# Second expert stage over whole rows: gate, up and down in turn through one region of 11.5 MB

## The chip, the core and the metric

The kernel runs on one core of one Trainium2 chip. The metric is the device time of one launch in microseconds, median of the runs. All data is fp32.

## The reference

Two transformer blocks in sequence over 256 tokens of width 1024. The first: modulation from a condition vector, sliding-window attention beside spatial gating, and a mixture of 32 experts of width 512. The second: two layers with a convolution and gated linear attention mixer; layer 0 ends in a dense SwiGLU, layer 1 in the mixture of 8 experts of width 2816, which the change touches:

```python
def _moe_swiglu(u, w_router, w_gate, w_up, w_down):
    xt = u.reshape(n_tok, dm)                                  # 256 x 1024
    logits = jnp.dot(xt, w_router)                             # 8 experts
    top_logits, top_idx = lax.top_k(logits, TOP_K)             # 2 of 8
    top_w = jax.nn.softmax(top_logits, axis=-1)
    ...
    h = jax.nn.silu(lax.ragged_dot(xs, w_gate, group_sizes)) * lax.ragged_dot(xs, w_up, group_sizes)
    ys = lax.ragged_dot(h, w_down, group_sizes) * top_w.reshape(-1)[order][:, None]
    out = jax.ops.segment_sum(ys, tok, num_segments=n_tok)
```

`w_gate` and `w_up` are 8 x 1024 x 2816, `w_down` is 8 x 2816 x 1024. Its output is gated, added to the scaled residual, and layer-normed into the kernel's output.

## The kernel before

One program for each engine, written out by hand with semaphores. SP issues nearly all weight loads, in the order of their use, into `ring`, six slots of 2 MB (16 KB per partition) in SBUF. `Ring` counts the loads: load number i goes to slot i mod 6 and waits until load i - 6 has been used (`ring_free`). The stages follow each other on TensorE (PE): first block, its experts (300 to 775 us), mixer of layer 0, dense SwiGLU, mixer of layer 1, and from about 1375 us the second expert stage, `second_experts`. VectorE (DVE) reads a flag there: when each expert has at most 80 tokens, `second_slots` runs on all engines (this is what runs here), otherwise `second_all`, which takes all tokens through every expert.

In `second_slots` an expert's tokens are gathered into 80 slots by a matmul with a 0/1 matrix (`dispatch`: `h_tok` by `pick` gives `xT`, 1024 rows by 80 slots). The expert's matmuls hold 64 columns of weights and stream the 80 slots; two halves `c` fill the 128 rows of PSUM. The result `y`, transposed in banks 4 and 5, is scaled into `yT` by DVE (L1388), turned back by PE (`turned`), copied to `y_slot` (L1364), spread to the tokens by the matmul with `pickT` (`combine_`), and added to `x` by DVE (L1260). These steps, with the turning of the weighted pick matrix (`weights_turned`), are the side work. `side_full` and `side_free` count its nine operations an expert, `SIDE2` gives each its PSUM bank.

The width 2816 is cut into five units of 512 columns and a tail of 256. The order on PE for a unit (`unit`, in an inner loop of five): gate by rows (for each of the 8 blocks k of the input, all four tiles f) into bank 6; up by tiles (for each f, all k) in two halves into banks 7 and 3; down into banks 4 and 5, which are cleared by a DVE memset (L1392, and once ahead of the stage at L1174) and then only added to. Side work of the expert before stands around the tail. ScalarE (ACT) applies SiLU to bank 6 into `silu_g` (L696), DVE multiplies by up into `hid` (L1358).

The units' weights have fixed places in slots of the ring. SP loads a unit with twelve DMAs of 512 KB (L425 gate, L429 up, L433 down): gate in four pieces of two k each, whose releases (`unit_free`) come piece by piece; up in four DMAs, all behind one release, when PE has used the whole of up; down in four pieces of 128 rows. Gate and up are read in rows of 512 columns (2 KB), the tail's in rows of 256 columns (1 KB), down in whole rows of 1024 columns (4 KB). The tail has places of its own and one DMA each of 1 MB (L438, L440, L442). The unit of the first expert and its tail are loaded while the mixer of layer 1 runs, as ring slots come free.

PE's matmuls are all recorded at L1628, transposes at L1636.

## Time and profile before

| | before |
|---|---|
| median of 3 runs | 2123.36 us |
| lowest, highest | 2122.05, 2128.01 us |
| span of the profiled execution | 2122.7 us |
| TensorE matmul busy | 1999.8 us (94%) |
| VectorE busy | 568.9 us (27%) |
| ScalarE busy | 201.7 us (10%) |
| HBM read | 653.76 MB |
| chain that ended last, by engine | PE 81%, DMA 11%, DVE 4%, SP's queue 2% |

The profile is of one execution; its span runs from the first to the last instruction. The busy share is a mean over stages that have different limits, so the stage is read by itself. Weight loads (PEld) run beside the matmuls. "Idle before" is the time for which the engine stood still ahead of an instruction, with what ended it behind the arrow; "issue" is a gap for which the profile shows no event. A matmul call in fp32 leaves two records. The chain is followed back from the last instruction, at each step to what released it. The queue named `q1` carries SP's loads; `q8` and `q14` carry the engines' programs.

### The profile page before, as it was taken

The page shows a single profiled execution, that of the slowest core. Times are in us where ns is not written, and L with a number is a line of the kernel's source. Part 1 is how long each engine was busy: PE and PEld are TensorE (multiplying, and loading weights), DVE is VectorE, ACT ScalarE, POOL GpSimd, SP SyncE. Part 2 cuts the span into 40 slices and gives each one's busy share as a digit, 9 for nine tenths or more (in the row PEclk, how much of TensorE's full clock was granted, in tenths as well). Part 3 has the DMA queues.
Part 4 walks back from the last instruction along what each step waited for, and adds up shares of the span by engine and source line. Part 5 has one row for each costly group of instructions (what it writes and reads, how often), then busy time and mean ns, then how long its engine had stood idle before and what let it go on. Part 6 is the DMA issues. An engine that isn't in the chain of part 4 may idle for free.

```text
span 2122.7 us, 68259 instructions
## 1 busy us (share of the span) xinstructions
PE 1999.8 (94%) x31257; PEld 1605.4 (76%) x31257; DVE 568.9 (27%) x1312; ACT 201.7 (10%) x332; POOL 19.2 (1%) x69
## 2 busy tenths in 40 slices
PE   6999989999999989999999999889899999989996
PEld 4777567778777757748767577589898999989895
DVE  4203342222223241263323523411011110101104
ACT  2112020000000001000000110110101101010100
POOL 1000000000000000000000000000000000000000
PEclk9999999999999999999999999899999999999998
DMA  9797659999999995327667533099999999999992
GB/s 352 233 359 289 238 204 377 422 424 420 421 422 425 421 380 218 120 85 293 221 219 281 194 119 119 20 368 372 395 380 395 382 380 395 383 394 370 388 389 91
DMA packets 245814, 655.82 MB, mean 309 GB/s; under 512 B 17364, under 2 KB 38260, under 8 KB 237556
## 3 DMA queue, kind: packets, MB, share of 16 engines
q1 hardware_dynamic: 237216, 647.41, 80.2%
q0 software_dynamic: 1456, 5.24, 0.7%
q10 hardware_dynamic: 7076, 2.20, 0.4%
q8 instruction: 51, 0.84, 0.2%
q14 instruction: 15, 0.12, 0.0%
HBM read 653.76 MB, written 1.05 MB: 308 GB/s over the span
## 4 chain that ended last, share of the span: by engine, by line
PE 81%; DMA 11%; DVE 4%; SPq 2%; issue 1%; DVEq 0%; ACT 0%
PE ps L1628 79%; DMA ring<-in_moe_w_up_dram 11%; PE ps L1636 2%; SPq L429 2%; DMA ring<-in_w_ada_dram 1%; DVE stat L1001 0%; DVE arena L1201 0%; DVE x L1108 0%; DVE tok L905 0%; DVE tok L1107 0%; DVE newton L898 0%; DVE hT L984 0%; DVE x L995 0%; DVE hT L918 0%; DVE arena L1073 0%
## 5 line engine op out<-in xcount | busy, mean ns | idle before, releaser
L1628 PE MATMUL ps<-arena,ring 128*64 128x80 f32 (+2 forms) x25216 | 882.5, 232 | 50.6 <-DMA ring<-in_moe_w_up_dram 46.2
L1628 PEld LDWEIGHTS ps<-arena,ring 128*64 128x64 f32 (+1 forms) x25216 | 867.6, 139 | 73.4 <-DMA ring<-in_moe_w_up_dram 50.2
L1628 PE MATMUL ps<-hT,ring 128*128 128x256 f32 (+1 forms) x1680 | 360.2, 386 | 4.1 <-DVE stat L922 2.2
L1628 PEld LDWEIGHTS ps<-hT,ring 128*128 128x128 f32 (+1 forms) x1680 | 309.3, 189 | 54.1 <-issue 8.2
L1628 PE MATMUL ps<-ring,arena 128*64 128x512 f32 (+1 forms) x880 | 273.8, 595 | 1.5 <-DVE stat L1536 1.1
L1628 PE MATMUL ps<-arena 128*128 128x128 f32 (+7 forms) x1296 | 230.1, 345 | 10.4 <-DVE arena L1473 5.6
L1628 PEld LDWEIGHTS ps<-ring,arena 128*64 128x64 f32 (+1 forms) x880 | 104.7, 159 | 150.7 <-issue 147.0
L1628 PEld LDWEIGHTS ps<-arena 128*128 128x128 f32 (+4 forms) x1296 | 158.1, 192 | 63.1 <-issue 42.7
L1358 DVE TENSOR_TENSOR arena<-arena,ps 128x160 f32<-128x160 f32 x88 | 28.3, 321 | 528.9 <-PE ps L1628 528.9
L1628 PE MATMUL ps<-ring,hT 128*128 128x512 f32 (+2 forms) x256 | 87.6, 500 | 0.0
L1260 DVE TENSOR_TENSOR x<-x,ps 128x512 f32<-128x512 f32 x104 | 71.6, 688 | 32.8 <-PE ps L1628 32.4
L1628 PEld LDWEIGHTS ps<-ring,hT 128*128 128x128 f32 x256 | 46.2, 191 | 38.0 <-issue 36.2
L696 ACT ACTIVATE arena<-ps 128x320 f32<-128x320 f32 x40 | 17.5, 437 | 541.0 <-PE ps L1628 541.0
L1201 DVE SCALAR_TENSOR_TENSOR arena<-arena,csT 128x512 f32<-128x512 f32 x84 | 63.2, 752 | 3.0
L1274 DVE TENSOR_TENSOR arena<-arena,ps 128x256 f32<-128x256 f32 x32 | 13.5, 421 | 180.0 <-PE ps L1628 180.0
L1628 PE MATMUL ps<-ring,csT 128*32 128x512 f32 x384 | 47.5, 616 | 7.5 <-DMA ring<-in_w_ada_dram 6.2
L674 ACT ACTIVATE arena<-ps 128x256 f32<-128x256 f32 x32 | 12.3, 384 | 436.8 <-PE ps L1628 436.8
L696 ACT ACT_TABLE_LOAD x40 | 51.3, 1283 | 6.2 <-issue 5.7
L1252 DVE COPY arena<-ps 128x512 f32<-128x512 f32 (+1 forms) x52 | 32.4, 623 | 59.1 <-PE ps L1628 58.8
L1293 DVE TENSOR_TENSOR arena<-ps,gB 128x512 f32<-128x512 f32 x32 | 20.6, 686 | 101.4 <-PE ps L1628 101.4
L1628 PEld LDWEIGHTS ps<-ring,csT 128*32 128x32 f32 x384 | 11.1, 111 | 30.7 <-issue 30.6
L1636 PEld LDWEIGHTS ps<-ident,arena 128*80 128x80 f32 (+1 forms) x164 | 18.9, 131 | 19.9 <-issue 14.2
(321 smaller groups left out, 737.4 us busy)
## 6 DMA issues: line engine op xcount, KB each, us to landing
ring<-in_moe_w_gate_dram SPq DMA_DIRECT2D x160, 512.0 KB, 10.0
ring<-in_moe_w_up_dram SPq DMA_DIRECT2D x160, 512.0 KB, 7.3
ring<-in_moe_w_down_dram SPq DMA_DIRECT2D x160, 512.0 KB, 10.3
ring<-in_w_gate_dram SPq DMA_DIRECT2D x32, 2048.0 KB, 14.9
ring<-in_w_up_dram SPq DMA_DIRECT2D x32, 2048.0 KB, 14.3
ring<-in_w_down_dram SPq DMA_DIRECT2D x32, 2048.0 KB, 12.6
ring<-in_w_in_dram SPq DMA_DIRECT2D x19, 2048.0 KB, 13.5
ring<-in_w_ada_dram SPq DMA_DIRECT2D x12, 2048.0 KB, 16.9
```

What stands on the lines that cost most here:

```text
L429: sp.dma_start(up_w[:, KP * p:KP * (p + 1), :], up[:, KP * p:KP * (p + 1), :])\
L674: act.activation(silu_g[:, j % 2, 0:n], ps[:, 6, 0:n], ACT.Silu).then_inc(q["silu_done"], 1)
L696: act.activation(silu_g[:, 0, 0:CH // P * CAP2], ps[:, 6, 0:CH // P * CAP2], ACT.Silu)\
L1201: ins = dve.scalar_tensor_tensor(out=part, in0=src, scalar=csT[:, 1, k:k + 1], in1=part, op0=ALU.mult, op1=ALU.add)
L1252: side_free(q, banks, dve.tensor_copy(xT[:, 4 * c:4 * c + 4, 0:width], ps[:, b, 0:4 * width].rearrange("p (a b) -> p a b", a=4)), i, k + c)
L1260: side_free(q, banks, dve.tensor_tensor(dst, dst, ps[:, b, :], ALU.add), i, k + c)
L1274: dve.tensor_tensor(hid[:, j % 2, 0:n], silu_g[:, j % 2, 0:n], ps[:, 7, 0:n], ALU.mult)\
L1293: ins = dve.tensor_tensor(y_slot[0:width, cols], ps[0:width, 4 + half, :], gB[0:width, 1, cols], ALU.mult)
L1358: dve.tensor_tensor(hid[:, 0, c0:c0 + n], silu_g[:, 0, c0:c0 + n], ps[:, bank, c0:c0 + n], ALU.mult)\
L1628: ins = pe.matmul(*args, **kw)
L1636: ins = pe.transpose(*args)
```

## The change

`second_slots` takes an expert in three passes over the whole width, instead of in units. One region of 88 KB per partition (`HELD` = 8 x 2816 words), the start of the ring, holds in turn all of gate, all of up and all of down. Gate and up are loaded in eight pieces, one for each k: 128 rows of 2816 columns, 11,264 B per partition, 1.44 MB in one DMA. Down is loaded in 22 pieces of 128 rows, 4 KB per partition, as before. A piece waits for the last piece of the pass before that lies on its bytes (`stream_needs`), and every piece has its own release (`held_free`; for the last of down it is `y_full`). `Ring.FIRST` turns the numbering of the slots, so that the stage begins at slot 0, and the first gate waits for the slots that it covers.

All passes over gate and up run by rows, k outside and the 22 tiles f inside (`rows_in`), and start their banks themselves. Gate goes to banks 0 to 3, up to banks 4 to 7, six tiles to a bank; down goes to banks 0 and 1. In the gate pass, row k = 0 takes the tiles of banks 2 and 3 first, and only then waits for DVE to have read `y`. SiLU goes from gate's banks to `hid2` in four spans of up to 480 columns, when the whole pass is done, and up is multiplied into it in four spans. The side work uses banks 2 and 3 alone and stands between the rows of the up pass: behind k = 1 a wait for SiLU, behind k = 2 `turned`, behind k = 3 and 4 a half of the combine each, behind k = 5 the weights; the dispatch for the next expert stands between up and down. The memsets of banks 4 and 5 go. So do those of `y_slot`, `pickT` and `yT` on GpSimd ahead of the stage (only layer 0 clears the first two). The first expert stands unrolled, without the side work of an expert before it, ahead of a loop over the other seven, on PE and DVE; SP does the same. `second_all` is rewritten for the same loads; it does not run here.

```diff
-SIDE2 = (0, 1, 2, 3, 0, 1, 2, 3, 0)
-UP_BANKS = (7, 3)
+SIDE2 = (2, 3, 2, 3, 2, 3, 2, 3, 2)
+GATE_BANK, UP_BANK, Y_BANK = 0, 4, 0
...
+def stream_pieces():
+    out = []
+    for block in (GATE, UP, DOWN):
+        n, width = (TF, D) if block == DOWN else (KD, F2)
+        out += [(block, j, j * width, (j + 1) * width) for j in range(n)]
+    return out
+def stream_needs():
+    own = stream_pieces()
+    n = len(own)
+    needs = []
+    for i, (_, _, lo, hi) in enumerate(own):
+        def touches(k):
+            _, _, a, b = own[k % n]
+            return a < hi and lo < b
+        needs.append(max(k for k in range(i - n, i) if touches(k)))
+    return needs
...
+    FIRST = 2
...
-        i, s = self.seq, self.seq % SLOTS
+        i, s = self.seq, (self.seq + self.FIRST) % SLOTS
...
+        hid2 = view(0, TF * CAP2)
...
+        flat = ring[:, :, :].rearrange("p s n -> p (s n)")
+        held_rows = flat[:, 0:HELD].rearrange("p (k n) -> p k n", k=KD)
+        held_down = flat[:, 0:HELD].rearrange("p (f n) -> p f n", f=TF)
...
+        def side_op(i, k):
+            return i * len(SIDE2) + (k - 4)
+        def bank_spans(cap):
+            return [(f * cap, min(BANK_TILES, TF - f) * cap) for f in range(0, TF, BANK_TILES)]
...
-            def load_unit(e, c0, waits):
-                gate, up, down = expert_cols(wg, e, c0, CH), expert_cols(wu, e, c0, CH), expert_rows(wd, e, c0, CH)
-                for p in range(PIECES):
-                    sp.wait_ge(*waits(p))
-                    sp.dma_start(gate_w[:, KP * p:KP * (p + 1), :], gate[:, KP * p:KP * (p + 1), :])\
-                      .then_inc(gate_piece[p], 16)
-                sp.wait_ge(*waits(PIECES))
-                for p in range(PIECES):
-                    sp.dma_start(up_w[:, KP * p:KP * (p + 1), :], up[:, KP * p:KP * (p + 1), :])\
-                      .then_inc(up_block, 16)
-                for f in range(PIECES):
-                    sp.wait_ge(*waits(PIECES + 1 + f))
-                    sp.dma_start(down_w[:, f:f + 1, :], down[:, f:f + 1, :]).then_inc(down_piece[f], 16)
...
+            pieces, needs = stream_pieces(), stream_needs()
+            def load_piece(e, block, j):
+                if block == DOWN:
+                    sp.dma_start(held_down[:, j, :], expert_rows(wd, e, 0, F2)[:, j, :]).then_inc(down_full[j], 16)
+                else:
+                    src = expert_cols(wg if block == GATE else wu, e, 0, F2)[:, j, :]
+                    sp.dma_start(held_rows[:, j, :], src).then_inc(held_full[j], 16)
+            last = len(pieces) - 1
+            for (block, j, lo, hi), need in zip(pieces, needs):
+                if need >= 0:
+                    sp.wait_ge(held_free, need + 1)
+                else:
+                    sp.wait_ge(ring_free, MOE2_SEQ - SLOTS + 1 + (hi - 1) // SLOT)
+                load_piece(0, block, j)
             with sp.Fori(1, NE2) as e:
-                load_unit(e, 0, lambda j: (unit_free, e * (FREES * UNITS) + (j + 1 - FREES)))
-                load_tail(e, [(tail_free, e * 2 - 1), (tail_free, e * 2), (PH[2]["y_full"], e)])
-                more_units(e)
+                for (block, j, lo, hi), need in zip(pieces, needs):
+                    if need == -1:
+                        sp.wait_ge(PH[2]["y_full"], e)
+                    else:
+                        sp.wait_ge(held_free, e * last + (need + 1 + (need < 0)))
+                    load_piece(e, block, j)
...
+                if layer == 0:
+                    pool.memset(y_slot, 0.0).then_inc(cleared, 1)
+                    pool.memset(pickT, 0.0).then_inc(cleared, 1)
...
+                        act.wait_ge(q["gate_full"], i + 1)
+                        for b, (at, n) in enumerate(bank_spans(CAP2)):
+                            act.activation(hid2[:, at:at + n], ps[:, GATE_BANK + b, 0:n], ACT.Silu)\
                                .then_inc(q["silu_done"], 1)
...
-                if layer:
-                    step(dve.memset(ps[:, 4:6, 0:4 * CAP2], 0.0), wait=False)
...
+                def product(i):
+                    dve.wait_ge(q["silu_done"], i * 4 + 4)
+                    dve.wait_ge(q["up_full"], i + 1)
+                    for b, (at, n) in enumerate(bank_spans(cap)):
+                        dve.tensor_tensor(hid2[:, at:at + n], hid2[:, at:at + n], ps[:, UP_BANK + b, 0:n], ALU.mult)\
+                           .then_inc(q["hid_ready"], 1)
...
+                def expert(i, first):
                     build_pick(i + 1)
-                    with dve.Fori(0, UNITS) as u:
-                        for h in range(2):
-                            product(i * (UNITS + 1) + u + 1, i * halves + u * 2 + (h + 1), h * 2 * cap, 2 * cap,
-                                    UP_BANKS[h])
-                    slotted(i)
-                    product(i * (UNITS + 1) + (UNITS + 1), i * halves + halves, 0, TAIL // P * cap, UP_BANKS[0])
-                    combined(q, SIDE2, i, 2)
-                    picked(q, SIDE2, i, 6, cap)
+                    if not first:
+                        slotted(i)
+                        for c in range(4):
+                            added(i, c)
+                    weighted(i)
+                    product(i)
+                    moved(side_op(i, 7))
                     build_pickw(i + 1)
-                    dispatched(q, SIDE2, i, 7, cap)
                     dve.wait_ge(q["y_full"], i + 1)
                     for half in range(2):
                         ks = slice(4 * half, 4 * half + 4)
-                        ins = dve.tensor_tensor(yT[:, ks, :], ps[:, 4 + half, 0:4 * cap].rearrange("p (a b) -> p a b", a=4),
+                        ins = dve.tensor_tensor(yT[:, ks, :], ps[:, Y_BANK + half, 0:4 * cap]
+                                                .rearrange("p (a b) -> p a b", a=4),
...
-                    dve.memset(ps[:, 4:6, 0:4 * cap], 0.0).then_inc(q["y_free"], 1)
+                build_pick(0)
+                build_pickw(0)
+                dve.memset(stat[:, 127:128], 0.0).then_inc(q["y_free"], 1)
+                moved(0)
+                gained_x()
+                expert(0, True)
+                with dve.Fori(1, NE2) as i:
+                    expert(i, False)
                 slotted(NE2)
-                combined(q, SIDE2, NE2, 2, True)
+                for c in range(4):
+                    added(NE2, c, True)
...
+                def rows_in(i, nth, bank, done, between, order=range(TF)):
+                    for k in range(KD):
+                        pe.wait_ge(held_full[k], i * 32 + 16 * (nth + 1))
+                        for n, f in enumerate(range(TF) if k else order):
+                            if k == 0 and nth == 0 and f == 0:
+                                pe.wait_ge(q["y_free"], i + 1)
+                            at = f % BANK_TILES * cap
+                            for c in range(2):
+                                last = mm(ps[c * HALF:(c + 1) * HALF, bank + f // BANK_TILES, at:at + cap],
+                                          held_rows[:, k, f * P + c * HALF:f * P + (c + 1) * HALF], xT[:, k, 0:cap],
+                                          start=(k == 0 and f % BANK_TILES == 0), stop=(k == KD - 1),
+                                          skip_group_check=True)
+                        last.then_inc(held_free if k < KD - 1 else done, 1)
+                        if k in between:
+                            between[k]()
+                    free(1, held_free)
+                def down(i):
+                    for f in range(TF):
+                        pe.wait_ge(down_full[f], i * 16 + 16)
+                        if f % BANK_TILES == 0:
+                            pe.wait_ge(q["hid_ready"], i * 4 + (f // BANK_TILES + 1))
+                        for dt in range(KD):
+                            for c in range(2):
+                                last = mm(ps[c * HALF:(c + 1) * HALF, Y_BANK + dt // 4, (dt % 4) * cap:(dt % 4 + 1) * cap],
+                                          held_down[:, f, dt * P + c * HALF:dt * P + (c + 1) * HALF],
+                                          hid2[:, f * cap:(f + 1) * cap], start=(f == 0 and dt % 4 == 0),
+                                          stop=(f == TF - 1), skip_group_check=True)
+                        last.then_inc(held_free if f < TF - 1 else q["y_full"], 1)
...
+                def turned(i):
+                    pe.wait_ge(q["y_free"], i + 1)
+                    for half in range(2):
+                        pe.wait_ge(q["side_free"], side_op(i, 0))
+                        for j in range(4):
+                            last = tr(ps[0:cap, SIDE2[half], j * P:(j + 1) * P], yT[:, 4 * half + j, :], ident[:, :])
+                        last.then_inc(q["side_full"], 1)
+                def combine_two(i, t):
+                    pe.wait_ge(q["side_free"], side_op(i, 2 + 2 * t))
+                    for half in range(2):
+                        pe.matmul(ps[:, SIDE2[2 + 2 * t + half], :], pickT[0:cap, t, :],
+                                  y_slot[0:cap, half * CH:(half + 1) * CH], start=True, stop=True)\
+                          .then_inc(q["side_full"], 1)
+                def weights(i):
+                    pe.wait_ge(q["side_free"], side_op(i, 6))
+                    pe.wait_ge(q["pick_ready"], i * 2 + 2)
+                    for t in range(TT):
+                        last = tr(ps[0:cap, SIDE2[6], t * P:(t + 1) * P], pickw[:, t, 0:cap], ident[:, :])
+                    last.then_inc(q["side_full"], 1)
+                def dispatch_to(i):
+                    pe.wait_ge(q["pick_ready"], i * 2 + 3)
+                    for c in range(2):
+                        pe.wait_ge(q["side_free"], side_op(i, 6 + c))
+                        tokens_out(SIDE2[7 + c], c, cap).then_inc(q["side_full"], 1)
...
+                def expert(i, first):
+                    late = BANK_TILES * 2
+                    pe.wait_ge(q["side_free"], 2 if first else side_op(i, 0))
+                    rows_in(i, 0, GATE_BANK, q["gate_full"], {}, [*range(late, TF), *range(late)])
+                    between = {1: lambda: pe.wait_ge(q["silu_done"], i * 4 + 4), 5: lambda: weights(i)}
+                    if not first:
+                        between |= {2: lambda: turned(i), 3: lambda: combine_two(i, 0), 4: lambda: combine_two(i, 1)}
+                    rows_in(i, 1, UP_BANK, q["up_full"], between)
+                    dispatch_to(i)
+                    down(i)
+                pe.wait_ge(q["pick_ready"], 1)
+                for c in range(2):
+                    tokens_out(SIDE2[7 + c], c, cap).then_inc(q["side_full"], 1)
+                expert(0, True)
+                with pe.Fori(1, NE2) as i:
+                    expert(i, False)
                 turned(NE2)
-                pe.wait_ge(q["side_free"], 9 * NE2 + 11)
-                combine_(q, SIDE2, NE2, 2, cap)
-                pe.wait_ge(q["side_free"], 9 * (NE2 + 1) + 6)
+                combine_two(NE2, 0)
+                combine_two(NE2, 1)
...
```

## Rows read from the trace of the kernel before

**Rows 1.** By stretches: length, engines' busy us (records), granted clock, DMA share, GB/s

```profile
400.00:430.00 30.00, 30.00 (x588) 22.91 (x587) 8.62 (x20) 2.05 (x3) 0.00 (x0) 1.00 1.01 422
1900.00:2000.00 100.00, 94.98 (x2447) 91.55 (x2443) 13.01 (x30) 10.49 (x13) 0.00 (x0) 0.98 1.03 381
```

**Rows 2.** By form, 1379 to 2100 us: busy, mean ns, idle before, releaser

```profile
L1628 PE MATMUL ps<-arena,ring 128*64 128x80 f32 x16896 | 607.2, 235 | 47.3 <-DMA ring<-in_moe_w_up_dram 46.2 <-DVE arena L1252 0.8 <-issue 0.3
```

**Rows 3.** Timeline, TensorE: start, us, instruction, records, idle before, releaser

```profile
1379.44 17.97 PE L1628 MATMUL ps<-arena,ring 128*64 128x80 f32 x512 [0.81 <-DVE arena L1252]
1430.52 15.02 PE L1628 MATMUL ps<-arena,ring 128*64 128x80 f32 x384 [2.44 <-DMA ring<-in_moe_w_up_dram]
2096.61 2.43 PE L1628 MATMUL ps<-arena,ring 128*64 128x80 f32 x64
```

**Rows 4.** SP's waits (total, times, longest) and the chain (start, us)

```profile
SPq L429 <- PE ps L1628: 154.1, 38, 5.4
...
1510.81 9.81 DMA ring<-in_moe_w_up_dram
```

**Rows 5.** By stretches of 4 us in the second expert stage

```profile
1412.00:1416.00 4.00, 1.58 (x47) 1.44 (x43) 0.00 (x0) 1.72 (x2) 0.00 (x0) 1.00 1.04 407
1420.00:1424.00 4.00, 4.00 (x122) 4.00 (x120) 0.00 (x0) 0.00 (x0) 0.00 (x0) 1.00 1.05 386
1432.00:1436.00 4.00, 4.00 (x96) 4.00 (x96) 0.32 (x1) 0.00 (x0) 0.00 (x0) 0.79 1.03 397
1472.00:1476.00 4.00, 4.00 (x123) 4.00 (x119) 1.21 (x5) 0.00 (x0) 0.00 (x0) 1.00 0.85 290
```

**Rows 6.** Timeline of TensorE, the side work of one expert

```profile
1816.14 1.07 PE L1636 MATMUL ps<-ident,arena 128*80 128x128 f32 x8
1819.51 3.70 PE L1628 MATMUL ps<-arena 80*128 80x512 f32 x8
1823.04 0.38 PE L1636 MATMUL ps<-ident,arena 128*80 128x128 f32 x2
1823.27 3.69 PE L1628 MATMUL ps<-arena 128*128 128x80 f32 x32
```

**Rows 7.** DMA view, 400 to 700 us, packets

```profile
DMA packets 16486, 126.51 MB, mean 422 GB/s; under 512 B 960, under 2 KB 960, under 8 KB 11366
```

**Rows 8.** Instructions by form, 1379 to 2100 us, ScalarE and VectorE

```profile
L696 ACT ACT_TABLE_LOAD x39 | 50.0, 1283 | 1.8 <-issue 1.3
L1260 DVE TENSOR_TENSOR x<-x,ps 128x512 f32<-128x512 f32 x32 | 22.0, 689 | 9.9 <-PE ps L1628 9.9
L696 ACT ACTIVATE arena<-ps 128x320 f32<-128x320 f32 x40 | 17.5, 437 | 541.0 <-PE ps L1628 541.0
L1388 DVE TENSOR_TENSOR arena<-ps,gate_col 128x320 f32<-128x320 f32 x16 | 7.1, 487 | 15.6 <-PE ps L1628 15.6
L1392 DVE MEMSET ps<- 128x640 f32 x7 | 4.1, 592 | 1.5 <-DVE arena L1388 1.5
```

**Rows 9.** By stretches, and the DMA queues (packets, MB), 0 to 300 us

```profile
0.00:300.00 300.00, 270.99 (x2059) 190.01 (x2060) 97.73 (x270) 52.06 (x111) 11.48 (x57) 0.98 0.78 281
...
q8 instruction: 16, 0.26, 0.4%
```

**Rows 10.** DMA view, 1650 to 2000 us, packets and queues

```profile
DMA packets 62465, 134.83 MB, mean 385 GB/s; under 512 B 3936, under 2 KB 10843, under 8 KB 62465
q1 hardware_dynamic: 62465, 134.83, 103.6%
```

**Rows 11.** Timeline of TensorE, gaps without a releaser in first passes over loops

```profile
317.83 2.26 PE L1628 MATMUL ps<-arena,ring 128*64 128x64 f32 x70 [1.61 <-issue]
...
1461.29 0.36 PE L1628 MATMUL ps<-arena,ring 128*64 128x80 f32 x4 [0.28 <-issue]
```

**Rows 12.** DMA issues: instruction, count, KB each, median us from issue to landing

```profile
ring<-in_moe_w_up_dram SPq DMA_DIRECT2D x160, 512.0 KB, 7.3
out_dram<-x SPq DMA_DIRECT2D x2, 512.0 KB, 2.7
```

230 lines of the change are left out of this document (80 added, 150 removed).

## Prediction

> **What bounds the kernel now.** I read the time by stretches first. The expert loop of the first block (300 to 775 us) keeps TensorE without a gap at clock 1.00, while the DMA engines move 422 GB/s; the second expert stage, which the change rewrites, has TensorE at 95% and clock 0.98, with the DMA engines full at 381 GB/s [rows 1]. The stage's weights come to 8 experts x 3 matrices x 1024 x 2816 x 4 B = 276.8 MB.
>
> Then the matmuls of the stage by form: 16,896 records (a matmul call leaves two) and 46.2 us of idle time that ends with a landing of `up` weights [rows 2]. The timeline of TensorE shows where. From 1379.44 the first 512 records run in 17.97 us, 35.1 ns each, later units of 384 in 13.52, 35.2 each; a wait stands ahead of 25 runs, 2.44 us of it ahead of the one at 1430.52 [rows 3]. The chain explains the wait: `up_w` is released as one block, when all of `up` has been used; only then does SP issue the four loads, and the last of them lands some 9.8 us later, behind the other loads in the queue; SP waited 154.1 us in all for that release [rows 4]. The DMA engines are busy over all of it, so the wait is one for bandwidth as much as for the release.
>
> Some runs take longer than their records: 15.02 us for 384 at 1430.52 [rows 3]. In a stretch of this run the granted clock is 0.79 [rows 5]. Seven runs show it, by 1.5 to 1.7 us each, **11.1 us** together; each is one that began behind a wait of about 2.4 us.
>
> So the stage runs from its first gate matmul at 1379.44 to the end of its last down matmul at 2099.04: 719.6 us. Less 46.2 of DMA waits, 0.3 of one gap without releaser and 11.1 of low clock, **662.0 us** are TensorE's own. The parts agree: 16,896 x 35.2 ns = 594.7 us, and per expert the side work takes 1.07 (turning yT), 3.70 (combine), 0.38 (weights turned) and 3.69 us (dispatch) [rows 6], 8.8 of which 0.4 overlap; 8.4 x 8 = 67; sum 662.
>
> **Part 1, the matmuls.** The change issues the same 1056 calls of 64 weight columns by 80 slots per expert and the same side matmuls, only in another order (k outside, f inside, for up as well). Gate was already ordered so, up by tile, and all run at 35.2 ns a record, so the order costs nothing: 662 us stay.
>
> **Part 2, the transfers.** Gate and up come as eight pieces each, one row of 11,264 B per partition, instead of 2 KB rows (1 KB in the tail). In the stage of before, stretches of nearly only 2 KB rows move 386 GB/s, of 4 KB rows (down) 407, and those with the tail's 1 KB rows 290 [rows 5]. The first expert loop has 16 KB rows for two thirds of its bytes and 4 KB rows for one third, and moves 422 [rows 7]; with 407 for its third, the 16 KB rows make 430. Per packet that is a line (161 ns for 4 KB, 610 for 16 KB on each of 16 engines), and 11 KB on it gives 426 GB/s: an estimate, since no transfer of before has such rows; ends 386 (no gain) and 430. An expert is then 23.07 MB / 0.426 + 11.53 / 0.407 = 54.2 + 28.3 = **82.5 us**, against 662 / 8 = 82.75 of TensorE. They are even, but the DMA has a lead: all of gate 0 (11.5 MB, 27 us of transfer) is in the region before the stage, since its last pieces wait only for the ring slots of `w_out_2`, free at some 1351 us, 28 us ahead. From then on a piece is released when TensorE has used it, 3.1 us (88 records) after the one before, and needed again 24.8 us later. A load of 1.44 MB takes 3.4 us, so TensorE waits only when the DMA has fallen 24 us behind in all. At 82.5 it never does; even at 400 GB/s throughout (86.5 us an expert) it falls behind by 3.7 x 8 = 30 us, and shows about 6. So the waits on `up` go: **-46.2**, and with them the low clock that followed the long ones: **-11.1**.
>
> **Part 3, what is late next.** The side work moves into the up pass, between rows k. All its waits have cover. SiLU of four spans of 480, 480, 480 and 320 columns: 437 ns for 320, a table load 1283 [rows 8], so some 2.2 us, within the two rows (6.2 us) ahead of the wait; with a single table load before it still inside, and only with one before each of the four (7.3 us) would 1.1 us an expert show. The product: four multiplies, at most 2.5 us by 0.49 for 320 columns [rows 8], the first of 0.7 us under the dispatch's 3.62. yT's two copies (0.89 us) lie under the first 20 calls of gate that go to banks 2 and 3 (1.4 us). DVE's copies and sums of 512 columns (0.69 us each at L1260, two behind each piece of side work) lie under a row of 3.1. SP has 38 issues an expert for 63: nothing. Ahead of the stage the memset of banks 4 and 5 at L1174 falls out of DVE's serial chain (**-0.6**), behind it the one of the same shape at L1392 with its step (**-0.8**) [rows 8]; in return the last combine has two banks instead of four, so its third matmul waits for the second sum: **+0.9** by a sum and a hop. The pool's smaller clear is off the path.
>
> **Part 4, TensorE's program.** The loop body grows, and this is the step that I trust least. The instruction queue brought 0.26 MB in the first 300 us for 2059 records, all straight code: 126 B a record [rows 9]. The first block's loop body has 600 records (76 KB), the second's of before 384 in the unit and some 240 around it (80 KB). Neither is loaded again when it turns: from 1650 to 2000 us the packets of the weights' queue are all the packets there are [rows 10]. The body after has 2112 + 50 = 2162 records, 0.27 MB, and no trace here shows one of that size staying. If it does not stay, every expert loads 17 packets of 16 KB anew, which is 0.8% more traffic, and two prices fall on TensorE. First the jump back, 6 times (the first expert stands unrolled ahead of a loop of 7). Bounds: 0 (the jumps of before show no gap) and some 5 us (512 KB of `up` land in 7.3 us in the full queue, and this is a 32nd of the bytes) [rows 12]; the only long gap of TensorE without a releaser in a first pass over a loop's code is 1.61 us [rows 11], and the output's 512 KB land in 2.7 from an idle queue [rows 12]; I take 2.5, near the latter: **+15.0**. Second, running ahead of the loading at 35.2 ns a record, a packet each 4.5 us. The first pass of this stage over its code (80 KB, 5 packets) showed 0.28 us, that of the first expert loop (76 KB) 1.61 [rows 11]; 0.06 and 0.32 us a packet, times 136, are 8 and 44; 0 is the lower end. I take the former, the same stage at the same rate with a full queue: **+7.6**. Gaps of 2.5 us were followed by a low clock in about half the cases of before; two such: **+3.0**.
>
> On this the Trainium skill speaks (Runtime: NRT & Kernel Launch, Instruction fetch mechanics): TensorE's instruction memory holds 128 KiB, refilled in 16 KiB blocks, crossing a block is mostly hidden, and a taken branch out of the window costs a fetch. The rows bear out the blocks (16 packets are 0.26 MB) and that 80 KB turn without reload; no row shows a body over 128 KiB. By its rule the jumps cost something and the packets nearly nothing, which would leave 7 us less than my sum.
>
> **Sum**: 2122.7 - 46.2 - 11.1 - 0.3 - 0.6 - 0.8 + 0.9 + 15.0 + 7.6 + 3.0 = 2090.2. The span of the profiled run (2122.7) is 0.7 below the median of the three (2123.4), so **2091**.
>
> **The rivals.**
> - Likeliest, 0.50: as summed, 2091; with jumps at 1.6 and free packets 2075, with packets at 0.32 us 2127.
> - Program loading costs nothing seen (0.24): the body stays, or the jump's target is fetched in time. 2122.7 - 58.1 + 0.7 = 2065. For it: no jump of before shows a gap. Against: 0.27 MB is 3.4 times the largest body seen to stay.
> - The long rows bring nothing (0.10): gate and up at 386 GB/s, an expert 59.8 + 28.3 = 88.1 us. Then 8 x 88.1 less the 29.9 of the preloaded gate, and 3.1 + 2.5 until the first piece flows and the last is used: 680.5, against 662, and the loading gaps hide in it. 2122.7 - (719.6 - 680.5) = 2084. Against: the 16 KB rows at 430.
> - A handover stalls (0.08): SiLU, the product or yT's copy is late, or a release is awaited that comes a row later than I read. Its price is 2 to 3 us an expert on top of the clean case, 2065 + 20 = 2085. For it: all banks are taken, so each handover has one order only.
> - Slower (0.08): code arrives slower than TensorE runs through it. Before, almost all calls of the stage ran from code that stayed; after, none does. A packet is used up in 4.5 us. If its fetch takes t under full DMA queues and only one is under way, each of 136 costs t - 4.5 us. The gain of 58 less 18 for the jumps is gone at 0.29 us a packet, t = 4.8; at t = 5.3 the kernel takes 2065 + 18 + 136 x 0.8 = 2192. For it: 512 KB of `up` take 7.3 us to land here [rows 12], and the 1.61 us gap came some 58 KB into a first pass. Against: 0.28 us over five packets in this very stage.
>
> **How the numbers follow.** A difference under 0.3% (6.4 us) can't be told from none. Three of the four faster cases lie between 2065 and 2091, and the likeliest reaches to 2127 where the packets cost what the first loop's pass shows. The range goes from 2062 (the clean case, 3 us lower for its small terms) to 2114 (the packets at 0.23 us); outside lie the slower case (0.08), the likeliest's upper tail (some 0.06) and a little below the clean case. Faster by over 0.3%: 0.87; within: 0.05 (that tail); slower: 0.08.
>
> **What would show it.** Right: the DMA waits of TensorE between 1380 and 2080 near zero; 426 GB/s in stretches of gate and up, with 11 KB packets; an expert every 83 to 87 us; packets of the instruction queue all through the stage, about 17 an expert; a gap of 2 to 3 us without releaser once an expert, at the loop's end. Wrong: no such packets (then 2065), gaps at regular distances of 128 records (then 2110 and more), waits on DMA in the late experts (the rate), or idle time ended by ScalarE or VectorE between rows 1 and 5 of up or at the first down tile (a handover). The DMA's rate matters only below about 405 GB/s on average; should there be less work for TensorE than I count, it would be the next bound at once.

## The result, and the profile after

| us | before | after |
|---|---|---|
| median (4 runs each) | 2123.79 | 2242.36 |
| lowest, highest | 2122.05, 2128.01 | 2236.38, 2245.17 |
| span of the profiled execution | 2122.7 | 2234.6 |
| stage, first gate to last down matmul | 719.6 | 836.0 |
| of it gaps without releaser | 0.3 | 133.1 |
| of it DMA waits | 46.2 | 0 |
| what is left over 662.0 (mostly low clock) | 11.1 | 40.9 |

The changed kernel takes 1.0557 times as long [1.0531, 1.0583]. The forecast of 2091 was wrong in its sign. The stage is 116.4 us longer; it begins 4.2 us earlier (at 1375.19; an experiment that leaves all ahead of it as before begins at 1376.14, so this is no effect of the change), and what follows it takes 0.3 less: 116.4 - 4.2 - 0.3 = 111.9, the difference of the spans.

First the matmuls by form and TensorE's waits, the views of [rows 2]. The waits' columns are total, times and longest.

```profile
L1669 PE MATMUL ps<-arena,ring 128*64 128x80 f32 x16896 | 638.6, 238 | 133.1 <-issue 132.3 <-DVE arena L1401 0.7
...
PE ps L1669 <- issue: 133.1, 85, 6.0
```

In all of the stage TensorE waits for no DMA, no VectorE and no ScalarE. It stands still 85 times with no event that would release it. The timeline shows two kinds of such gaps, around the first turn of the loop (columns as in [rows 3]; 1578.87 is the loop's first instruction).

```profile
1564.55 4.64 PE L1669 MATMUL ps<-arena,ring 128*64 128x80 f32 x127 [2.20 <-issue]
1569.72 3.20 PE L1669 MATMUL ps<-arena,ring 128*64 128x80 f32 x86 [0.52 <-issue]
1578.87 2.67 PE L1669 MATMUL ps<-arena,ring 128*64 128x80 f32 x36 [5.95 <-issue]
1582.43 15.71 PE L1669 MATMUL ps<-arena,ring 128*64 128x80 f32 x384 [0.89 <-issue]
```

One at the jump, six times 5.4 to 5.95 us, 34.1 together; and 79 others, 99.0 us together, most of them behind runs of 127 or 128 records. The 16 packets of [rows 9], of 16,384 B each, brought 2059 records, 127 B a record (the prediction's 126 came from the rounded 0.26 MB), so a packet holds some 128 records; from here on a record is counted as 128 B. The queue's packets are now there while the loop turns, where [rows 10] had none: the first line is from the DMA view of 1650 to 2000 us, the second from the page, where before had 51.

```profile
q8 instruction: 61, 1.00, 1.1%
...
q8 instruction: 193, 3.16, 0.5%
```

By stretches (columns as in [rows 1]): behind the jump the clock is 0.74; over the late experts TensorE is busy for 84% and the DMA engines, which stood at full share before, are at 0.88.

```profile
1572.00:1592.00 20.00, 13.16 (x280) 12.88 (x276) 1.23 (x4) 0.00 (x0) 0.00 (x0) 0.74 0.64 235
1650.00:2000.00 350.00, 293.31 (x7183) 277.45 (x7183) 29.26 (x60) 9.33 (x15) 0.00 (x0) 0.95 0.88 329
```

In the last down pass, where the loads end (411 GB/s from 2186 to 2190 us, 28 from 2190 to 2195), 704 records, 5.5 packets' worth, run without a gap:

```profile
2186.43 24.79 PE L1669 MATMUL ps<-arena,ring 128*64 128x80 f32 x704
```

So the waits for weights have gone and waits for the program have come. **Theory A**: the loop's body is too large to stay, and while the DMA queues are full its code comes more slowly than TensorE runs through it. **Theory B**: something in the new order or the long transfers does it, and the packets only go with it.

### The profile page after: what moved, and what is told of

Read it like the earlier page. It is cut to its first block, busy times and chain, and to the rows that moved or that the text cites. A ratio compares the mean times of both kernels' runs of the same rounds, so it can differ in the third digit from the quotient of the medians.

```text
span 2234.6 us, 66761 instructions
## 1 busy us (share of the span) xinstructions
PE 2026.5 (91%) x31241; PEld 1617.4 (72%) x31241; DVE 548.9 (25%) x1240; ACT 155.4 (7%) x284; POOL 17.4 (1%) x66
## 4 chain that ended last, share of the span: by engine, by line
PE 88%; issue 7%; DVE 4%; DMA 1%; DVEq 0%; SPq 0%; ACT 0%
PE ps L1669 85%; PE ps L1677 2%; PE ps L2224 2%; DMA ring<-in_w_ada_dram 1%; DVE stat L1012 0%; DVE arena L1210 0%; DVE x L1119 0%; DVE tok L916 0%; DVE tok L1118 0%; DVE newton L909 0%; DVE hT L995 0%; DVE x L1006 0%; DVE hT L929 0%; DVE arena L1084 0%; DVE stat L910 0%
## 5 line engine op out<-in xcount | busy, mean ns | idle before, releaser
L1669 PE MATMUL ps<-arena,ring 128*64 128x80 f32 (+2 forms) x25216 | 913.7, 234 | 136.6 <-issue 134.1
L1669 PEld LDWEIGHTS ps<-arena,ring 128*64 128x64 f32 (+1 forms) x25216 | 886.7, 140 | 180.1 <-issue 174.4
L1669 PE MATMUL ps<-arena 128*128 128x128 f32 (+5 forms) x1224 | 192.3, 323 | 10.1 <-DVE arena L1514 5.6
L1669 PEld LDWEIGHTS ps<-arena 128*128 128x128 f32 (+3 forms) x1224 | 142.2, 188 | 48.2 <-issue 29.3
L1379 DVE COPY arena<-ps 80x512 f32<-80x512 f32 x16 | 11.0, 687 | 345.9 <-PE ps L1677 345.0
L708 ACT ACTIVATE arena<-ps 128x480 f32<-128x480 f32 (+1 forms) x32 | 14.6, 544 | 758.1 <-PE ps L1669 758.1
L1417 DVE TENSOR_TENSOR arena<-ps,gate_col 128x320 f32<-128x320 f32 x16 | 7.1, 486 | 230.3 <-PE ps L1669 230.3
L2224 PE MATMUL ps<-arena 80*128 80x512 f32 x64 | 34.9, 671 | 1.8 <-DVE arena L1379 1.1
L1261 DVE COPY arena<-ps 128x512 f32<-128x512 f32 x34 | 23.5, 692 | 44.5 <-PE ps L1669 44.5
```

Source lines behind the costliest of these rows:

```text
L708: act.activation(hid2[:, at:at + n], ps[:, GATE_BANK + b, 0:n], ACT.Silu)\
L1261: side_free(q, banks, dve.tensor_copy(xT[:, 4 * c:4 * c + 4, 0:width], ps[:, b, 0:4 * width].rearrange("p (a b) -> p a b", a=4)), i, k + c)
L1379: taken(dve.tensor_copy(y_slot[0:cap, half * CH:(half + 1) * CH], ps[0:cap, SIDE2[half], :]), n)
L1669: ins = pe.matmul(*args, **kw)
L2224: pe.matmul(ps[:, SIDE2[2 + 2 * t + half], :], pickT[0:cap, t, :], y_slot[0:cap, half * CH:(half + 1) * CH], start=True, stop=True)\
```

## The experiments

The runs with a ratio were repeated beside the kernel before; e3, e4, e6, e7, e8 and e9 are one run each.

**e1_unrolled: the kernel before, its inner loop written out.** Same matmuls in the same order, same transfers; only TensorE's loop body is 2162 records instead of 626.

```diff
                 with pe.Fori(0, NE2) as i:
-                    with pe.Fori(0, UNITS) as u:
+                    for u in range(UNITS):
                         unit(i, u)
```

> The kernel before, with only the inner loop of five units on TensorE written out five times: the same matmuls, transfers and waits, but the loop's body has 2162 records instead of 626, as in the changed kernel. Theory A (program loading: a body over some 1024 records is loaded anew each time it turns, a packet of 16 KB for 128 records, one at a time and slower than TensorE runs): some 17 packets an expert on the instruction queue, gaps without a releaser about every 128 records, one gap of 5 to 6 us at each of 7 jumps, and 2160 to 2230 us. Theory B (the new order, the long rows or the banks make the gaps, the program's size does not): no gaps, about 50 instruction packets in all, 2124 us.

Measured: 2269.84 us, ratio 1.0693 [1.0675, 1.0711]. The page's instruction queue, and the timeline around a jump:

```profile
q8 instruction: 196, 3.21, 0.6%
...
1477.71 2.43 PE L1628 MATMUL ps<-arena,ring 128*64 128x80 f32 x64
1483.30 0.62 PE L1628 MATMUL ps<-arena,ring 128*64 128x80 f32 x10 [3.16 <-issue]
1486.82 13.41 PE L1628 MATMUL ps<-arena,ring 128*64 128x80 f32 x309 [2.89 <-issue]
```

The stage takes 866.0 us: gaps without releaser 155.4, DMA waits 4.4 (with the loads and their releases as before, so the slower TensorE alone hides the others), left over 44.2. The time is above the range expected under A (2160 to 2230), and the gap at a jump comes mostly in two parts, with 10 records between them. The size of the code alone makes the old kernel slower than the changed one. A holds in kind, B falls.

**e1a_under and e1b_over: where is the limit?** Four units in the inner loop and one written out (1010 records, some 129 KB), and two units in a loop of two and one written out (1394, some 178 KB). The edit of e1b_over:

```diff
-                    with pe.Fori(0, UNITS) as u:
-                        unit(i, u)
+                    with pe.Fori(0, UNITS // 2) as h:
+                        unit(i, h * 2)
+                        unit(i, h * 2 + 1)
+                    unit(i, UNITS - 1)
```

> The kernel before, with four units in TensorE's inner loop and the fifth written out: a body of 1010 records. Theory A: under the size that stays, so 2124 us and nothing on the instruction queue from the second expert on. If the size that stays lay between 626 and 1010 records: 8 packets an expert and 2130 to 2160 us. Theory B: 2124 us.

> The kernel before, with two units in an inner loop that turns twice and the fifth written out: a body of 1394 records. Theory A: over the size that stays; 11 or more packets an expert, 5 to 6 us at the jump and some gaps, 2135 to 2190 us. Theory B: 2124 us.

Measured: 2216.83 (ratio 1.0442 [1.0424, 1.0459]) and 2211.49 (1.0421 [1.0404, 1.0439]), with 123 and 147 packets against 51. The expectation for 1010 records failed: they don't stay. Both times are above what was expected for a body that is loaded anew (2130 to 2160 and 2135 to 2190). The longer body isn't the slower one: e1a_under has 59.6 us of gaps without releaser and still 52.2 of DMA waits in its stage, e1b_over 73.1 and 39.4. From the page of e1a_under:

```profile
q8 instruction: 123, 2.02, 0.4%
```

**e3_small_loads: the changed kernel with idle DMA queues.** The loads of experts 1 to 7 are cut to 16 columns a row; code and matmuls are the same.

```diff
+                few = 16 if type(e) is not int else None
                 if block == DOWN:
-                    sp.dma_start(held_down[:, j, :], expert_rows(wd, e, 0, F2)[:, j, :]).then_inc(down_full[j], 16)
+                    sp.dma_start(held_down[:, j, 0:few], expert_rows(wd, e, 0, F2)[:, j, 0:few]).then_inc(down_full[j], 16)
...
+                    src = expert_cols(wg if block == GATE else wu, e, 0, F2)[:, j, 0:few]
+                    sp.dma_start(held_rows[:, j, 0:few], src).then_inc(held_full[j], 16)
```

> The changed kernel, with the loads of experts 1 to 7 cut to 16 columns a row (the other weights of these experts are stale, so their products are not the reference's); TensorE's instructions and waits are the same. Theory A with a packet's time set by the transfers beside it: the gaps every 128 records vanish, the jumps cost 2 to 4 us each instead of 5.7, and the span is 2075 to 2095 us. Theory A with a packet's time of its own: gaps and span as in the changed kernel, 2235. Theory B with long rows as the cause: no gaps at all, 2065.

Measured: 2109.05, above the 2075 to 2095 expected. Timeline around a jump, and the queues from 1650 to 2000 us:

```profile
1643.01 2.67 PE L1670 MATMUL ps<-arena,ring 128*64 128x80 f32 x36 [3.32 <-issue]
1645.92 4.31 PE L1670 MATMUL ps<-arena,ring 128*64 128x80 f32 x115 [0.24 <-issue]
1649.77 28.73 PE L1670 MATMUL ps<-arena,ring 128*64 128x80 f32 x825
...
q1 hardware_dynamic: 21744, 1.25, 3.9%
q8 instruction: 75, 1.23, 1.5%
```

The same 193 packets are loaded in the run, but behind the jump 825 records and more run without a gap: a packet comes in less than the 4.5 us in which TensorE uses one. The jump still costs, 2.9 to 3.3 us. Of the 33.4 us of gaps left, 10.3 are in expert 0, whose loads are full, 18.5 at the six jumps. What is left over 662 falls to 12.7. The clock, ahead of the first jump and from there on (columns as in [rows 1]):

```profile
1377.00:1540.00 163.00, 152.74 (x4036) 147.39 (x4032) 19.38 (x37) 6.22 (x10) 1.05 (x2) 1.00 0.42 153
1540.00:2085.00 545.00, 521.52 (x13246) 499.33 (x13242) 56.68 (x115) 17.37 (x29) 0.00 (x0) 0.97 0.05 7
```

Ten gaps of up to 1.83 us leave the clock at 1.00; with the jumps' gaps of 2.9 to 3.3 us it is 0.97.

**e4_short_rows: the changed kernel, each piece of gate and up as four DMAs of 704 columns**, packets of 2816 B instead of 11,264, in case a fetch waits behind long packets.

```diff
-                    sp.dma_start(held_rows[:, j, :], src).then_inc(held_full[j], 16)
+                    for c0 in range(0, F2, 704):
+                        sp.dma_start(held_rows[:, j, c0:c0 + 704], src[:, c0:c0 + 704]).then_inc(held_full[j], 16)
...
-                        pe.wait_ge(held_full[k], i * 32 + 16 * (nth + 1))
+                        pe.wait_ge(held_full[k], i * 128 + 64 * (nth + 1))
```

> The changed kernel, each gate and up piece loaded by four DMAs of 704 columns (rows of 2816 B instead of 11,264 B); the rest is the same. If a packet of program waits behind the long packets of weights: gaps of TensorE without a releaser fall from 133 us to under 60, and the time to 2150 to 2180 us. If only the load on the DMA engines counts, not the size of its packets: 2230 to 2245 us.

Measured: 2235.49, gaps 133.9, as expected if the size of the packets ahead doesn't matter (down's stayed at 4 KB). Its first gate pass shows the beat most cleanly:

```profile
1398.09 4.64 PE L1670 MATMUL ps<-arena,ring 128*64 128x80 f32 x128 [1.55 <-issue]
1404.29 4.64 PE L1670 MATMUL ps<-arena,ring 128*64 128x80 f32 x128 [1.55 <-issue]
1410.48 4.64 PE L1670 MATMUL ps<-arena,ring 128*64 128x80 f32 x128 [1.55 <-issue]
```

A packet of code each 6.2 us, of which TensorE needs 4.64 (this first pass has no jump behind it: straight code is enough).

**e6_no_loop: the changed kernel, the loop over experts 1 to 7 written out on TensorE.** No code is used twice and nothing jumps.

```diff
-                with pe.Fori(1, NE2) as i:
+                for i in range(1, NE2):
                     expert(i, False)
```

> The changed kernel, TensorE's loop over experts 1 to 7 written out, so there is no jump back; everything else is the same. Theory A: the six gaps of 5.4 to 6.0 us at the jumps go (34 us) and most of the low clock behind them (some 10 us), the gaps every 128 records stay: 2190 to 2205 us. If the long gaps belong to the handover of y and not to the jump: 2235 to 2242 us.

Measured: 2169.64, further down than expected. The stage takes 769.6 us, gaps 89.2, left over 18.4; no gap is over 2.94 us. Against the changed kernel that is 66.4 us less: 34.1 are the gaps at the jumps, 9.8 other gaps, 22.5 what is left over 662. By stretches, the stages of before, of the changed kernel and of this run:

```profile
1379.00:2099.00 720.00, 673.12 (x17296) 648.36 (x17296) 95.36 (x222) 69.95 (x87) 1.04 (x2) 0.98 1.00 373
1375.00:2211.00 836.00, 702.62 (x17280) 664.20 (x17280) 76.46 (x152) 23.59 (x39) 1.04 (x2) 0.96 0.86 322
1377.00:2147.00 770.00, 680.28 (x17280) 643.30 (x17280) 76.54 (x152) 23.59 (x39) 1.05 (x2) 0.99 0.91 349
```

The clock rises from 0.96 to 0.99. This is one run. There is a second way to read the same 66.4 us: 181 packets come in the run, 12 fewer than with the loop, and 66.4 / 12 is 5.5 us a packet. In the stage, the changed kernel and this one load:

```profile
q8 instruction: 148, 2.42, 1.1%
...
q8 instruction: 136, 2.23, 1.1%
```

836.0 us for 148 packets are 5.65 each, 769.6 for 136 are 5.66; e4_short_rows has 835.3 for 148, 5.64, and e1_unrolled 866.0 for 150, 5.77. With idle queues, in e3_small_loads, the 148 packets take 708.1 us, 4.78 each.

**e7_third: what the transfers can do alone.** TensorE computes only 8 of the 22 tiles; all weights are loaded.

```diff
                             at = f % BANK_TILES * cap
+                            if f >= 8:
+                                continue
...
-                        for dt in range(KD):
-                            for c in range(2):
+                        for dt in range(KD if f < 8 else 1):
+                            for c in range(2 if f < 8 else 1):
```

> The changed kernel without most of TensorE's matmuls of the stage: of the 22 tiles of gate and up only eight are computed, of down eight and one call each for the rest (the others' results are left out), the loads and their order are the same; the body has some 850 records. It measures the transfers by themselves: by my estimate 426 GB/s for the rows of 11 KB and 407 for those of 4 KB, an expert every 82.5 us. Theory A: no instruction packets from the third expert on, and some 2065 to 2080 us, set by the DMA engines. If the long rows bring nothing (386 and 407): an expert every 88 us and 2105 to 2120 us.

Measured: 2049.78, below the range expected. From 1650 to 2000 us the rate is 418 GB/s at full share, 83 us an expert. A stretch of nearly only down rows and one of nearly only gate and up rows:

```profile
1674.00:1678.00 4.00, 3.05 (x74) 2.73 (x68) 0.00 (x0) 0.00 (x0) 0.00 (x0) 1.00 1.03 410
...
1682.00:1686.00 4.00, 1.40 (x6) 0.86 (x6) 0.00 (x0) 0.00 (x0) 0.00 (x0) 0.50 1.04 425
```

The estimate of 426 GB/s for 11 KB rows holds (425), and that of 407 for 4 KB (410). The other half of the expectation failed: the body, 846 records by the trace, doesn't simply stay. The page's queue:

```profile
q8 instruction: 95, 1.56, 0.3%
```

At four of the six jumps stands a gap of 5.95 to 6.20 us, and code is loaded behind it (8 packets from 1700 to 1780 us); at the jumps near 1609 and 1944 us there is none, and no packet comes from 1597 to 1680 or from 1931 to 2014 us. So the same body was loaded anew in some turns and stayed in others.

**x1_units7: longer rows with a smaller body.** From the kernel before: three units of 7 tiles and one tile, 818 records; gate and up in rows of 3584 B (4 KB in the last unit), `up` released by pieces.

```diff
-UNITS = F2 // CH
-TAIL = F2 - UNITS * CH
+UNITS, TILES = 3, 7
+UNIT = TILES * P
...
-                sp.wait_ge(*waits(PIECES))
-                for p in range(PIECES):
...
+                    for p in range(PIECES):
+                        sp.wait_ge(*waits(j))
```

> A mended version: three units of seven tiles (896 columns) in TensorE's inner loop and one tile written out, 818 records in the body; the third unit is loaded eight tiles wide, so gate and up have rows of 3.5 and 4 KB instead of 2 and 1; the up pieces are released one by one, as the changed kernel does. Theory A (the size that stays lies between 626 and 1010 records, nearer to the latter, as the 1010 come to 127 KB with the waits not counted): no instruction packets from the second expert on, TensorE's waits for DMA fall from 46 us to under 20, and 2075 to 2105 us. If the size that stays is below 818: 7 packets an expert and over 2150 us.

Measured: 2172.99, ratio 1.0217 [1.0198, 1.0235]. No DMA wait is left, but seven jumps take 41.2 us, one of them here, and 49.6 us go in other gaps; 115 packets:

```profile
1559.31 1.33 PE L1627 MATMUL ps<-arena,ring 128*64 128x80 f32 x32
1566.53 0.93 PE L1627 MATMUL ps<-arena,ring 128*64 128x80 f32 x9 [5.90 <-issue]
```

818 records don't stay either. A clean miss: the time is in the range of the other case, "over 2150".

**x2_wide_tail: rows of 3 KB in the last unit, a body of 626 records.** Units of 4 tiles as before, but the tail's two tiles are loaded with the last unit, six tiles wide; `up` runs by rows and is released in four pieces.

```diff
-UNITS = F2 // CH
-TAIL = F2 - UNITS * CH
+UNITS, TILES = 5, 4
+UNIT = TILES * P
+LAST = F2 - (UNITS - 1) * UNIT
...
+                    for p in range(PIECES):
+                        unit_ready([up_piece[p]], n)
```

> A version with TensorE's body as short as before (units of four tiles in the inner loop and two tiles written out: 626 records). The last unit and the tail are loaded together, six tiles wide, so the tail's rows of 1 KB and a fifth of the unit's rows of 2 KB become rows of 3 KB; up is used by rows and released in four pieces, as the changed kernel does it. Theory A (the program's size was the whole cost of the change, and the transfers bound the kernel before): no instruction packets from the second expert on; an expert takes some 87.7 us by 386, 398 and 407 GB/s against 89.5, and the kernel 2095 to 2112 us. If only the late release of up cost time, and the rate does not: down to 2085. If the order by rows costs TensorE something: 2124 or more.

Measured: 2128.01, ratio 1.0014 [1.0005, 1.0023]. The instruction queue has 50 packets, so the body stays, and the 1 KB rows are gone. No gain all the same. TensorE's waits, two stretches of one expert, the whole stage, and one run of records behind a wait:

```profile
PE ps L1628 <- DMA ring<-in_moe_w_gate_dram: 20.2, 32, 0.6
PE ps L1628 <- DMA ring<-in_moe_w_up_dram: 20.1, 32, 0.6
...
1656.00:1660.00 4.00, 4.00 (x120) 4.00 (x120) 1.67 (x5) 0.00 (x0) 0.00 (x0) 1.00 0.42 111
1680.00:1700.00 20.00, 20.00 (x582) 19.97 (x579) 0.64 (x2) 0.44 (x1) 0.00 (x0) 1.00 1.05 393
...
1379.00:2108.00 729.00, 684.12 (x17296) 644.81 (x17294) 94.92 (x221) 28.89 (x55) 1.04 (x2) 1.00 0.98 373
1710.65 1.33 PE L1628 MATMUL ps<-arena,ring 128*64 128x80 f32 x32 [0.63 <-DMA ring<-in_moe_w_gate_dram]
```

The 46.2 us on `up` have become 40.3 on `up` and gate, in waits of at most 0.6 us, and what is left over 662 is 22.7 instead of 11.1. That isn't low clock, which is 1.00 over the whole stage: the waits of 0.6 us never lowered it. But 32 records behind such a wait take 1.33 us, where 35.2 ns each make 1.13; for 64 waits that is some 13 of the 22.7 us (an estimate), and the rest is open. So what the better clock gave back, the many restarts took (the profile is of the slowest of eleven executions, 2133.71). Once an expert, while TensorE does side work and releases nothing, the DMA queue runs dry (0.42, 111 GB/s), so that the average from 1650 to 1990 is 382, as before, though full stretches reach 393. I read it as the amount loaded ahead that decides here, not the release; no run varies it by itself.

**e8_690 and e9_754: what size stays?** The kernel before with 32 and 64 tiny matmul calls more per expert, 690 and 754 records (88 and 97 KB), all else the same. The edit of e9_754 (e8_690 has 32):

```diff
                     pe.wait_ge(q["hid_ready"], i * halves + halves)
+                    for _ in range(64):
+                        mm(ps[0:32, 6, 0:1], ident[:, 0:32], ident[:, 0:1], start=True, stop=True)
```

> The kernel before with 32 small matmul calls more an expert (one column of 32 rows, result not used): a body of 690 records, 88 KB. If the size that stays lies above it: about 51 instruction packets in all and 2124 us plus some 10 for the calls. If below: some 48 packets more and over 2180 us.

> The same with 64 such calls: 754 records, 96 KB. If the size that stays lies between 96 and 103 KB: about 51 packets and 2124 plus some 20 us. If below 96 KB: some 50 packets more and over 2190 us.

Measured: 2141.01 and 2176.52. The page's queue for e9_754, and its calls in the timeline with what follows them:

```profile
q8 instruction: 51, 0.84, 0.2%
...
1468.55 4.78 PE L1628 MATMUL ps<-ident 128*32 128x1 f32 x128
1473.26 26.93 PE L1628 MATMUL ps<-arena,ring 128*64 128x80 f32 x696
```

Both stay: 51 packets, and gaps without releaser of 0.2 and 0 us. Their times are over the expected ones for another reason: the calls take 2.19 and 4.78 us an expert, 18 and 38 us in all, and in e9_754 the clock is low as well (696 records in 26.93 us are 38.7 ns each against 35.2; over its stage the granted clock is 0.96, before 0.98). So of the bodies run, those up to 754 records (97 KB) stay in every turn and 818 (105 KB) in none. It isn't a sharp limit by size alone: the 846 records of e7_third, with TensorE waiting for weights and at a granted clock of 0.68 to 0.72, stayed in some turns.

## Why the prediction was wrong

**What bounds the kernel now, Parts 1 and 2: right in the rates.** The order costs nothing seen (825 records in 28.73 us in e3_small_loads, 34.8 ns each); the long rows move 425 GB/s in e7_third against the estimate of 426, an expert's transfers take 83 us against 82.5. The 46.2 us of DMA waits went to 0, but that alone proves nothing for the long rows: in e1_unrolled, with the rows and releases of before, the slower TensorE took them down to 4.4 as well. No run shows the long rows beside a TensorE at full pace.

**Part 3: right.** No gap of TensorE in the stage ends with VectorE or ScalarE, in e3_small_loads neither, where the stage takes 708.1 us and there is less slack, so each cover named held. Behind the stage the first turning waits 0.99 us instead of 1.86 (forecast 0.8 less), and the combine takes 7.86 us to the end of its last matmul instead of 7.20 (forecast +0.9).

**Part 4: the body doesn't stay, as forecast (142 packets more; forecast 136), but each price was too low.**

| term, us | forecast | measured |
|---|---|---|
| jumps | +15.0 (6 x 2.5) | +34.1 (6 x 5.7) |
| packets | +7.6 (0.06 each) | +99.0 in 79 gaps (0.7 a packet) |
| low clock, and what else is left over 662 | -11.1 +3.0 | +29.8 (11.1 to 40.9) |

Together 162.9 against 14.5, so 148.4 too little; less 4.0 us for what lies ahead of and behind the stage (-4.5 measured, -0.5 forecast) that is the whole error of the sum (2234.6 - 2090.2 = 144.4).

The step that failed is the choice of the row for a packet. I took 0.28 us over five packets, "the same stage at the same rate with a full queue" [rows 11]. It was no such thing. The DMA view of before shows when the stage's packets come: from 1380 to 1395 us (first line), none from 1395 to 1455, while TensorE turns five times on the 384 records of the unit, and from 1455 to 1475 (second line), when it goes on behind the inner loop and the gap of 0.28 us stands (1461.29).

```profile
q8 instruction: 3, 0.05, 1.3%
...
q8 instruction: 2, 0.03, 0.7%
```

So the row measured three packets in a row, then 60 us without any, then two. The changed kernel asks for one packet behind the other. It runs 267 records, two packets' worth, before its first gap (1375.19 to 1385.82), and from there its first expert shows the real price: by e4_short_rows 1.5 us of gap behind each 128 records. The rival "slower" had the mechanism right: a packet of code under full DMA queues takes t, TensorE uses one in 4.5 us, each costs t - 4.5. It got 0.08 on the strength of that row. By the first pass of e4_short_rows t is 6.2 us; over whole stages it is 5.64 to 5.77 in four kernels of unlike length (e6_no_loop, above). The deciding point was 4.8. That the time follows the number of packets, at one price, says that **the stage is bound by the arrival of TensorE's program**, and for the most part not by its work or its weights.

The second step is the jump. 2.5 us was taken from the output's 512 KB on an idle queue [rows 12]. With idle queues a jump shows 3.1 us of gap (e3_small_loads), in the changed kernel 5.7 (in e4_short_rows 4.1 to 5.8); the upper bound of 5 was exceeded. The forecast also had no term for the packets that each jump loads in vain (below), which e6_no_loop saves. I had the row for a full queue, 7.3 us for `up`, and chose the idle one.

The third is the clock. I had read that gaps of 2.4 us are followed by a low clock in half of the cases [rows 3, 5], and counted it twice only. With six gaps of 5.7 us and many of 1.5 to 2.4, 40.9 us are left over; without the jumps 18.4 (e6_no_loop), with a quarter of the gaps 12.7 (e3_small_loads). Not all of it is clock: 128 records behind a gap take 4.64 us, where 35.2 ns each make 4.51, which for 85 gaps is some 11 us (an estimate). The granted clock of the stage is 0.96, 0.99 in e6_no_loop and 0.98 before. That low clock goes with the jumps is shown (e3_small_loads, e6_no_loop). By how much it lengthened the stage isn't: where code comes too slowly, a slower TensorE also waits less for it.

On this the Trainium skill (Runtime: NRT & Kernel Launch, Instruction fetch mechanics) had said that a packet's crossing is mostly hidden and a taken branch out of the window costs a fetch. The branch does, here 5.7 us. The crossing was hidden with idle queues (825 records without a gap) and not with full ones (99.0 us): there the measurement decides.

**The gain that was left.** No run here reached it. Without load on the queues the changed kernel's matmuls take 708.1 us in the stage, and without most matmuls its transfers take 83 us an expert; both together, with a body of at most some 750 records, should come near the clean case of 2065 (an estimate). Such a kernel was not run: gate, up and down are 704 records of straight code each, and of the two shorter bodies that were run x1_units7 doesn't stay, and x2_wide_tail, by my reading, gives back the lead that whole rows have.

## What to carry to other kernels

Count the records of each engine's loop body before anything is written out: at 128 B each, a body of 754 stayed and one of 818 did not, and a body that doesn't stay is paid for at the rate at which code comes, here some 5.7 us for 128 matmul records while the DMA queues are full, with two packets more for each jump. Here 46 us of waits for weights were traded for 133 us of gaps, as the code had to come beside weights that fill the DMA engines. And a gap taken as the price of something must come from a place where that thing happens as often in a row as it will after the change: ask the DMA view when the packets came.

## What was not expected of the hardware

- **Each jump loads two packets more than the body holds.** Over the kernel before, e1_unrolled, e1a_under, e1b_over and the changed kernel load 145, 72, 96 and 142 packets more. Eight times the body, at 128 B a record, less the 4.9 packets that the body of before loads once, makes 130, 58, 82 and 130; the rest is 15, 14, 14 and 12 for 7, 7, 7 and 6 jumps. e6_no_loop, with no jump, loads 130 more, just what this makes. x1_units7 loads 64 where this makes 46. A single turn shows the same. The first line is the changed kernel from 1578.8 to 1683.9 us (2162 records, 16.9 packets), the second x1_units7 from 1468.6 to 1566.5 us (818 records, 6.4 packets):

```profile
q8 instruction: 19, 0.31, 1.1%
...
q8 instruction: 9, 0.15, 0.6%
```

  That the two packets are code behind the jump, fetched ahead and not used, fits this, but no row says what a packet holds.
- **The size that stays.** 97 KB stay and 105 KB don't, but for the turns of e7_third (846 records, 108 KB). With two packets fetched ahead (33 KB) the limit would be 129 to 137 KB, and the Trainium skill (Runtime: NRT & Kernel Launch, Instruction fetch mechanics) puts TensorE's instruction memory at 128 KiB. That the lookahead takes its share from it fits both, but wasn't tried by itself.
- **Why a packet takes 5.7 to 6.2 us under load stays open.** It isn't the length of the packets ahead: 2816 B instead of 11,264 gave 133.9 us of gaps instead of 133.1. Nor is it the packet's own transfer: from 1650 to 2000 us the changed kernel's 61 packets take 1.1% of 16 engines' time, 1.0 us each, and the 75 of e3_small_loads 1.5%, 1.1 us each. So the time under load goes before or behind the transfer, where no row shows it.
